# All weight blocks loaded as pairs: 1 MB loads in rows of 8 KB, one semaphore for each pair of ring slots

### What is the reference?

```python
def peer(h, w_q, sub_keys, u_tab, v_tab):
    q = (x @ w_q).reshape(T, PEER_HEADS, 2, PEER_HALF)
    s = jnp.einsum('thpc,hpnc->thpn', q, sub_keys)
    s1, i1 = lax.top_k(s[:, :, 0], PEER_TOPK)
    s2, i2 = lax.top_k(s[:, :, 1], PEER_TOPK)
    ...
    idx = jnp.take_along_axis(cidx, pos, axis=-1).reshape(T, PEER_HEADS * PEER_TOPK)
    g = jax.nn.softmax(top_s, axis=-1).reshape(T, PEER_HEADS * PEER_TOPK)
    def chunk_fn(args):
        xc, ic, gc = args
        uc = jnp.take(u_tab, ic, axis=0)
        a = jnp.einsum('cd,ckd->ck', xc, uc)
        wgt = gc * jax.nn.gelu(a, approximate=False)
        vc = jnp.take(v_tab, ic, axis=0)
        return jnp.einsum('ck,ckd->cd', wgt, vc)
```

### What was edited?

The host lays every two consecutive blocks of a streamed matrix side by side, so that a partition's row is 8 KB. Each load now fills two neighbouring slots of the same ring of four, and both slots share one semaphore. It is issued when the second of the two slots is free; both blocks of a pair are ready when the whole 1 MB has landed. Semaphore counts per pair are as they were per slot. Near the start, the first pair of the input projection goes out with the sixth modulation block, and loads of modulation blocks between weight loads are grouped in the same way. The order of blocks, the arithmetic and the bytes are unchanged.

```diff
--- before.py
+++ after.py
@@ -342,7 +342,7 @@
         first_loaded = sem("first_loaded")
         c_loaded = sem("c_loaded")
         mod_raw = [sem(f"mod_raw{j}") for j in range(MSLOTS)]
-        raw_ready = [sem(f"raw_ready{j}") for j in range(RING)]
+        raw_ready = [sem(f"raw_ready{j}") for j in range(RING // 2)]
         consts_ready = sem("consts_ready")
         pads_ready = sem("pads_ready")
         iota_ready = sem("iota_ready")
@@ -462,20 +462,21 @@
 
             def load(name, n, m_mod):
 
-                sp.dma_start(raw[:, m_mod % RING, :], one(io[name], n)).then_inc(raw_ready[m_mod % RING], 16)
+                s = m_mod % RING
+                sp.dma_start(raw[:, s:s + 2, :].rearrange("p s d -> p (s d)"), one(io[name], n)).then_inc(raw_ready[s // 2], 16)
 
             def stream(name, first, count, body):
 
                 m0, r0 = M0[name] + first, R0[name] + first
                 if count == body:
-                    for j in range(body):
-                        sp.wait_ge(lo_ready, r0 + j - RING + 1)
-                        load(name, first + j, m0 + j)
+                    for j in range(0, body, 2):
+                        sp.wait_ge(lo_ready, r0 + j - RING + 2)
+                        load(name, (first + j) // 2, m0 + j)
                     return
                 with sp.Fori(0, count // body) as i:
-                    for j in range(body):
-                        sp.wait_ge(lo_ready, i * body + (r0 + j - RING + 1))
-                        load(name, i * body + (first + j), m0 + j)
+                    for j in range(0, body, 2):
+                        sp.wait_ge(lo_ready, i * body + (r0 + j - RING + 2))
+                        load(name, i * (body // 2) + (first + j) // 2, m0 + j)
 
 
             def gates(i, span, n):
@@ -493,32 +494,33 @@
                 sp.dma_start(dst, src).then_inc(first_loaded, 16)
             conditioning()
             for k in range(KC):
-                if k % 4 == 3:
-                    load("in", k // 4, k // 4)
+                if k == 5:
+                    load("in", 0, 0)
                 sp.dma_start(shift_w[k], one(io["shift_w"], k)).then_inc(shift_loaded[k], 16)
                 mod_load(k)
-            load("in", 2, 2)
-            load("in", 3, 3)
+            load("in", 1, 2)
             for dst, src in small:
                 sp.dma_start(dst, src).then_inc(small_loaded, 16)
 
             n = MOD_FIRST
-            for m in range(RING, 10):
-                for _ in range(2):
+            for m in range(RING, 10, 2):
+                for _ in range(4):
                     mod_load(n)
                     n += 1
-                stream("in", m, 1, 1)
-            for m in range(RING):
-                if n < MOD_EARLY - 8:
-                    mod_load(n)
-                    n += 1
-                stream("out", m, 1, 1)
+                stream("in", m, 2, 2)
+            for m in range(0, RING, 2):
+                for _ in range(2):
+                    if n < MOD_EARLY - 8:
+                        mod_load(n)
+                        n += 1
+                stream("out", m, 2, 2)
             while n < MOD_EARLY - 4:
                 mod_load(n)
                 n += 1
-            for m in range(RING):
-                stream("out", RING + m, 1, 1)
+            for m in range(0, RING, 2):
+                stream("out", RING + m, 2, 2)
                 mod_load(n + m)
+                mod_load(n + m + 1)
 
             for layer in range(DEPTH):
                 stream(f"wq{layer}", 0, RING, RING)
@@ -552,11 +554,12 @@
                     for j in range(TURN):
                         if final and j >= TURN - RING and not after:
                             return
-                        sp.wait_ge(block_done, i * TURN + (v0 + j + 1))
-                        if not final or j < TURN - RING:
-                            load(name, i * TURN + (j + RING), v0 + j)
-                        else:
-                            load(after, j - (TURN - RING), v0 + j)
+                        if j % 2 or j % SPAN in PIECE_AT:
+                            sp.wait_ge(block_done, i * TURN + (v0 + j + 1))
+                        if j % 2 and (not final or j < TURN - RING):
+                            load(name, i * (TURN // 2) + (j + RING) // 2, v0 + j - 1)
+                        elif j % 2:
+                            load(after, (j - (TURN - RING)) // 2, v0 + j - 1)
                         span, at = j // SPAN, j % SPAN
                         if at in PIECE_AT and not (final and span):
                             gates(i, span + 1, PIECE_AT.index(at))
@@ -723,7 +726,7 @@
             def high(i, step, m, wait_free=True):
 
                 count = i * (16 * step // RING) + 16 * (m // RING + 1)
-                act.wait_ge(raw_ready[m % RING], count)
+                act.wait_ge(raw_ready[m % RING // 2], count)
                 if wait_free:
                     act.wait_ge(block_done, i * step + (m - RING + 1))
                 nc.scalar.activation(w_hi[:, m % RING, :], raw[:, m % RING, :], ACT.Copy).then_inc(hi_ready, 1)
@@ -1783,7 +1786,7 @@
                 def block_of(i, j, first=False, final=False):
 
                     s, b = (v0 + j) % RING, j % WBUFS
-                    pe.wait_ge(raw_ready[s], i * (16 * 8 // RING) + 16 * ((v0 + j) // RING + 1))
+                    pe.wait_ge(raw_ready[s // 2], i * (16 * 8 // RING) + 16 * ((v0 + j) // RING + 1))
                     pe.wait_ge(w_ready, i * 8 + (layer * N_KEYS + j + 1))
                     for half in range(2):
                         for t in range(ND_TILES):
@@ -1878,6 +1881,9 @@
         a[f"u{layer}"] = i["peer_u"][layer].reshape(N_KEYS, P, KC, P).transpose(0, 3, 2, 1).reshape(N_KEYS, P, D)
         a[f"v{layer}"] = i["peer_v"][layer].reshape(N_KEYS, P, D)
         a[f"uv{layer}"] = np.concatenate([i["peer_u"][layer], i["peer_v"][layer]], 1)
+    for name, _ in SEGMENTS:
+        n = len(a[name]) // 2
+        a[name] = a[name].reshape(n, 2, P, D).transpose(0, 2, 1, 3).reshape(n, P, 2 * D)
     a.update(constants())
     return {n: np.ascontiguousarray(v) for n, v in a.items()}
```

### What did one profiled run look like?

How to read it: one execution, slowest core, us unless ns; L and a number is a source line. 1 busy time by engine, 2 the same in 40 slices (tenths; PEclk the granted TensorE clock), 3 DMA queues, 4 the chain that set the end, 5 groups by cost and what they waited for, 6 DMA issues and landing times.

```text
span 2512.6 us, 38357 instructions
## 1 busy us (share of the span) xinstructions
PE 2295.6 (91%) x11829; PEld 1699.1 (68%) x11829; DVE 1727.8 (69%) x3913; ACT 912.1 (36%) x1695; POOL 1162.9 (46%) x673
## 2 busy tenths in 40 slices
PE   6797999999877999999989889999999999999998
PEld 3686999999874343343458479999999944444443
DVE  7986798888555666676748747998885344455555
ACT  3344446666542111111044444666665510000002
POOL 2623587777773222222229444777777821111110
PEclk9898999999998999999999899999999999999999
DMA  8423378999999999999933023679999999999994
GB/s 304 160 96 123 114 223 313 381 386 376 399 418 408 404 399 408 400 409 409 387 125 109 0 84 118 200 269 377 386 378 380 407 398 393 383 374 395 398 397 188
DMA packets 195778, 771.15 MB, mean 307 GB/s; under 512 B 21728, under 2 KB 22880, under 8 KB 160224
## 3 DMA queue, kind: packets, MB, share of 16 engines
q1 hardware_dynamic: 120512, 402.81, 43.0%
q0 software_dynamic: 36864, 268.45, 27.1%
q10 hardware_dynamic: 38304, 98.71, 10.1%
HBM read 701.08 MB, written 68.81 MB: 306 GB/s over the span
## 4 chain that ended last, share of the span: by engine, by line
PE 53%; DMA 20%; DVE 15%; POOL 5%; issue 5%; ACT 2%; SPq 0%; ACTq 0%; DVEq 0%; POOLq 0%
PE ps L1790 24%; DMA raw<-in_v 12%; PE ps L1553 7%; PE ps L1554 7%; PE ps L1555 7%; PE ps L1772 4%; DMA raw<-in_u 4%; POOL w_lo L603 4%; DVE ga L1088 2%; DVE ps L1289 2%; DVE ps L1370 1%; DVE work L1372 1%; PE ps L1725 1%; DMA uv_stat<-in_uv,picked 1%; ACT w_hi L729 1%
## 5 line engine op out<-in xcount | busy, mean ns | idle before, releaser
L603 POOL TENSOR_TENSOR w_lo<-raw,w_hi 128x1024 fp32r<-128x1024 f32 x330 | 796.8, 2421 | 512.8 <-ACT w_hi L729 511.5
L1790 PE MATMUL ps<-raw,work 128*128 128x512 f32 x2048 | 909.7, 605 | 63.7 <-DMA raw<-in_v 47.2
L1553 PE MATMUL ps<-h_hi,w_hi 128*128 128x256 f32 (+1 forms) x2560 | 776.9, 303 | 49.3 <-POOL w_lo L603 48.6
L1790 PEld LDWEIGHTS ps<-raw,work 128*128 128x128 f32 x2048 | 392.7, 194 | 579.4 <-issue 535.3
L1554 PE MATMUL ps<-h_lo,w_hi 128*128 128x256 f32 (+1 forms) x2560 | 756.5, 295 | 0.0
L1555 PE MATMUL ps<-h_hi,w_lo 128*128 128x256 f32 (+1 forms) x2560 | 756.1, 295 | 0.0
L1553 PEld LDWEIGHTS ps<-h_hi,w_hi 128*128 128x128 f32 x2560 | 494.3, 193 | 63.4 <-POOL w_lo L603 60.3
L1554 PEld LDWEIGHTS ps<-h_lo,w_hi 128*128 128x128 f32 x2560 | 495.0, 193 | 0.0
L1555 PEld LDWEIGHTS ps<-h_hi,w_lo 128*128 128x128 f32 x2560 | 493.9, 193 | 0.0
L729 ACT ACTIVATE w_hi<-raw 128x1024 fp32r<-128x1024 f32 x330 | 347.7, 1056 | 137.1 <-DMA raw<-in_u 64.7
L977 ACT ACTIVATE wgt<-dots (+1 forms) x256 | 53.1, 207 | 712.0 <-DVE uv_stat L1431 213.3
(11 more groups left out here) (201 smaller groups left out, 2521.7 us busy)
## 6 DMA issues: line engine op xcount, KB each, us to landing
raw<-in_u SPq DMA_DIRECT2D x256, 512.0 KB, 6.7
raw<-in_v SPq DMA_DIRECT2D x256, 512.0 KB, 8.7
a_dram<-ga ACTq DMA_DIRECT2D x128, 256.0 KB
g_dram<-work ACTq DMA_DIRECT2D x16, 2048.0 KB, 12.1
work<-a_dram ACTq DMA_DIRECT2D x120, 256.0 KB, 8.5
work<-in_mod_w SPq DMA_DIRECT2D x56, 512.0 KB, 10.3
hots<-in_mod_w SPq DMA_DIRECT2D x32, 512.0 KB, 3.6
raw<-in_wq SPq DMA_DIRECT2D x32, 512.0 KB, 3.5
```

The source lines that it names most:

```text
L603: nc.gpsimd.tensor_tensor(w_lo[:, m % RING, :], raw[:, m % RING, :], w_hi[:, m % RING, :].bitcast(F32), ALU.subtract).then_inc(lo_ready, 1)
L1553: mm(out, w_hi[:, s, cols], h_hi[:, k, first:], start=n == 0, stop=False)
L1790: last = mm(ps[:, Y_DENSE[NT - ND_TILES + t] + half, :], wf[:, b, t * P:(t + 1) * P], raw[:, s, half * 512:(half + 1) * 512], start=first, ...
```

### What were the times without the change?

| what | value |
| --- | --- |
| median of 3 runs | 2506.66 us (2502.25 to 2509.9) |
| span of the profiled execution | 2512.6 us |
| TensorE matmul busy | 2295.6 us (91%) |
| VectorE busy | 1727.8 us (69%) |
| GpSimd busy | 1162.9 us (46%) |
| ScalarE busy | 912.1 us (36%) |
| DMA, mean over the span | 307 GB/s, 771.15 MB |
| SyncE's queue q1 | 120512 packets, 402.81 MB, 43.0% of 16 engines |
| gather queue q0 | 36864 packets, 268.45 MB, 27.1% |
| loads of `u` and of `v` | 256 each, 6.7 and 8.7 us from issue to landing |
| chain that ended last | PE 53%, DMA 20% (`v` loads 12%, `u` loads 4%), DVE 15% |

### Did it help?

New time over old: 1.0587, so slower.

The changed kernel takes 2654.85 us (2646.3 to 2665.41) against 2507.79 us: a ratio of 1.0587, 95% interval 1.0555 to 1.0619, slower by 147 us. The forecast was 2555 us in a range of 2480 to 2620: the direction was right, the size was not.

A forecast was written before the change was run, and what follows sets the result against it. The two PEER stages decide, with TensorE and the DMA engines both at their limit in layer 1's v stage. Costs of 62 us less 12 us for larger packets gave plus 50 us: 2555 us, range 2480 to 2620.

The forecast's parts named there:

- in the v stages four blocks take two blocks of matmuls plus the landing of 1 MB: Layer 1's v stage: 6.9 us plus about 9 us landing for four blocks, 3.98 us a block, 32 us over 128 blocks.
- layer 0's v stage, 20 us: Layer 0's v stage, already slower with modulation weights beside it, was put at 20 us of loss.
- in the u stages 5 us each: Both u stages: slot free after the 2.4 us subtraction; a pair leaves one block less of slack, 5 us each.
- larger packets save 12 us in all: SyncE's loads: larger packets move 4% better on a third of the traffic, some 4 us per saturated stage, 12 us off.
- the prediction's strongest counter-case: DMA queues alternating by packet land 1 MB in about 7 us, v stages lose most waits: 2475 us; faster given 0.27.
- the stages apart from u and v, nothing: Outside the u and v stages: the prediction named no cost; the two PEER stages decide.
- 62 us for the pairs: Sum of the v and u stage costs of loading in pairs, before 12 us less for larger packets.

The follow-up runs named there:

- late request alone: Against the kernel before: SyncE waits until both slots of a pair are free, then issues two 512 KB loads with own semaphores; 2577.24 us, ratio 1.029.
- late readiness alone: Kernel before with 512 KB loads issued per free slot, but ScalarE and TensorE wait for both blocks of a pair; 2596.35 us, ratio 1.0373.

### Why the prediction got the direction and missed the size

**The main cause.** The kernel lost 147 us (2507.79 to 2654.85) because a ring of four slots that is asked for and released in pairs gives a load much less lead time (from its request to its first use) than one that goes slot by slot. Two delays make that up. The load of the first slot waits until its neighbour is free: with that delay alone, and a semaphore for each 512 KB load, the kernel took 2577.24 us, 69 us more than before. The first block can't be used before the second has landed: with that delay alone the kernel took 2596.35 us, 88 us more. With both, and the blocks apart in DRAM so that a row is 4 KB, it took 2733.98 us with two DMAs for a pair and 2715.49 us with one, 227 and 207 us more, beyond the sum, since the two use up the same time. Rows of 8 KB for 4 KB, with the pair's one load otherwise the same, give 61 us of it back (2715.49 to 2654.85). Not all of the loss is idle time: of the 135 us by which the profiled execution grew, 40 are a longer busy time of TensorE for the same matmuls (2295.6 and 2335.3 us), at a lower mean granted clock (0.963 and 0.955).

**Step: in the v stages four blocks take two blocks of matmuls plus the landing of 1 MB.** Right as a mechanism; that the size came out in layer 1 is luck. The chain there alternates between 7.1 us of matmuls (16 of them, two blocks) and the landing of a pair: 6.70 us with nothing ahead of it, 10.44 and 8.03 us with a gate load just ahead. The forecast was plus 32 us less about 4 for the packets; the stage went from 473.0 to 499.0 us, plus 26. But that was two misses that cancel: with pairs and rows of 4 KB the same stage took 530.5 us, plus 57.5, and the rows gave 31.5 of it back. Of the 57.5 us, 38 are idle time, near the 32 forecast, and 19.5 are matmuls that ran longer (TensorE busy for 469.3 us against 449.8, granted clock 0.96 against 0.99), for which the prediction had no term. And a mean landing time isn't enough: the forecast had it that 8.0 us of landing would hold the pace, the median in the changed kernel was 7.0 us, and still the stage lost 26. A pair that lands early gives nothing back, since the other pair's matmuls take their 7.0 us all the same.

**Step: layer 0's v stage, 20 us. It lost 47 us.** The term had been put down without a sum of its own. On SyncE's queue this stage carries modulation weights of 512 KB beside the gates, and its pairs land in a median of 8.7 us against 7.0 us in layer 1. It also loses on the clock. The windows of the kernel after in that stage (us, busy PE, PEld, DVE, ACT, POOL, granted clock, DMA share, GB/s), and behind them the matmuls on the chain in the second window:

```profile
1068.00:1078.00 10.00, 7.12 (x17) 2.85 (x15) 7.79 (x15) 0.50 (x2) 3.23 (x2) 0.98 1.01 404
1078.00:1087.00 9.00, 8.83 (x17) 3.83 (x18) 2.58 (x4) 0.89 (x1) 0.00 (x0) 0.83 1.01 411
1087.00:1094.00 7.00, 7.00 (x17) 3.11 (x17) 6.29 (x11) 1.39 (x5) 2.11 (x2) 1.00 0.87 332
...
1078.11 8.61 PE ps L1793 x16
```

TensorE stands idle for part of the first window while it waits for a pair; in the second the granted clock is 0.83, a mean of time at 2.4 GHz and at 1.2 GHz, and the chain has 8.61 us for 16 matmuls that take 7.14 us in the third, at 1.00. Over layer 0's v stage TensorE's busy time for the same 1024 matmuls rose from 458.7 to 477.0 us, the clock fell from 0.96 to 0.94. So 18 of the 47 us are matmuls that ran longer, and 29 are idle time. The prediction had no term for the clock. The Trainium skill (TensorE: Matmul & The Clock Gate, HAM oscillation — how this bites in real kernels) describes that a wait for data between groups of matmuls throttles the array for the group behind it. The trace agrees at this place, with 8.61 against 7.14 us, but not after every wait: 52 us later in the same stage TensorE waited 3.48 us for a load of 10.04 us, longer than the 2.9 us of the first window, and the next 16 matmuls took 7.13 us.

**Step: in the u stages 5 us each. They measured 25 and 28 us.** This is the largest error among the costs. "One block less of slack" was right, but it was never set against the landing time. In the middle of layer 1's stage, where TensorE also builds the gate tables of the latent tokens, it takes 3.76 us a block, so four blocks 15.0 us. One slot on its own is taken up by its load, 1.06 us of ScalarE's copy and 2.4 us of GpSimd's subtraction, so the load may take some 11 us (an estimate from these times). A pair is taken up by its load, one copy, two subtractions, and a gather issued between them: the chain shows 7.3 us beside a load of 6.87 us. That leaves 7.7 us for 1 MB, where the median is 6.9 us. The median fits, but there is no room for a late one: a load issued 1 us after a 2 MB store of gates took 13.40 us. In the last blocks of the stage, where no tables are built and a block takes less time, more is lost: 637 matmuls in 100 us with pairs, 695 in 95 us before (in the middle of the stage 2304 and 2521, each in 310 us). ScalarE's wait for `u` blocks rose from 20.1 us to 81.4 us in layer 1's stage, and TensorE's for the subtraction from 8.6 to 22.5 us. With half of the gather traffic left out of both kernels these stages lost only 14 and 9 us; the other 11 and 19 us come with the full gathers.

**Step: larger packets save 12 us in all. They saved 61 us.** The estimate took only the engine time for each byte, 24.1 against 25.0 bytes per ns (and by these figures 4% on a third of the traffic is 5 to 6 us in a stage of 420 us, not 4). What counted was the landing time, now that it stood on the chain. With 1 MB of a gather beside it, a pair in layer 1's v stage landed in 6.7 us with rows of 8 KB and in 8.2 us with rows of 4 KB, at 339 and 292 GB/s for all queues together. The mechanism of the prediction's strongest counter-case, that rows as long as the gather's win the pair as large a share, is borne out: while both queues had work they moved equal numbers of records, 66 of the gather and 68 of the pair with 4 KB rows (0.54 and 0.28 MB in 2 us), 48 and 48 with 8 KB rows (0.39 and 0.39 MB). So is its landing time of about 7 us in layer 1's v stage (median 7.0 us; 8.7 in layer 0's). Its outcome, 2475 us, isn't, since a landing of 7 us doesn't fit a lead time of 6.7, and behind a gate load it took 10.44 and 8.03. Of the 31.5 us that the rows gave back in layer 1's v stage, 15 are matmuls that ran faster (454.0 against 469.3 us busy). That layer 0's v stage got nothing back (544.2 and 544.1 us) stays open.

**Step: the stages apart from u and v, nothing.** They lost 9 us, 2.8 ahead of the first u stage and 6.6 between the layers. Between the layers the loss goes with the late request: 268.4 us for the changed kernel and with late request alone, 260.5 with late readiness alone, 261.8 before. Late readiness alone didn't lengthen the start either (271.7 against 272.8 us); the late request did (276.2), but that kernel has the changed order of loads near the start too, so which of the two it was isn't shown.

**The sum.** Forecast: 62 us for the pairs and 12 back. Measured: 207 us for the pairs (with 4 KB rows) and 61 back. The terms of the pairs were too small because they came from a mean landing time or from no sum at all, while the loss comes from the loads that land late, and some of the waits also cost clock; the term of the rows was too small because it took their engine time and not their share of the queues.

### To carry to other kernels

For a ring, write down the lead time from request to first use for each block and set it against the landing times' spread under load, not their median: here four slots in pairs left 6.7 us for 1 MB in v and 7.7 us in u, with landings of 6.7 to 13.4 us. Joining transfers halves the number of steps in the ring; in a ring of four slots that leaves one load in flight while the other pair is used. A pair that is requested as a whole and handed over as a whole cost more here (227 us) than the sum of both delays (156 us). Rows of 8 KB for 4 KB, as long as those of the gather beside them, were worth 61 us. Whether both can be had with more slots than four wasn't run.

### What did the runs show that was not expected?

- With half of the gather traffic left out (its rows 4 KB for 8 KB), the kernel before fell by 109 us, to 2398.36 us, and TensorE was busy for all of 420 us in layer 1's v stage. Until then it had stood idle for some 23 of 420 us there; that stage shows 34 of the 109 us, layer 0's v stage 48.
- Rows of 8 KB shortened the landing of a pair beside a gather from 8.2 to 6.7 us. The shares of the queues over a whole landing don't show why; a stretch of 2 us in which both have work does, with equal numbers of records of each queue whatever their size.
- A wait of TensorE for a load didn't always lower the clock: in layer 0's v stage 16 matmuls took 8.61 us after a wait of 2.9 us, and 7.13 after one of 3.48 us.
- Two loads of 512 KB issued together and one load of 1 MB in rows of 4 KB couldn't be told apart (ratios 1.089 and 1.0864, with intervals that overlap).
